# A gated conv and gMLP block on eight cores: the transposes of three norms, SIL and p by DMA on ScalarE's queue, and conv two chunks behind u

**Profiler page.** The page is one execution under the profiler, slowest core; times in us unless marked ns, Lnnn a source line. Parts: engine busy times, 40 slices in busy tenths (PEclk is TensorE's granted clock), DMA queues, the critical chain, the costliest instruction groups (busy, mean ns, idle before and its releaser), DMA issues.

```text
span 4860.2 us, 82167 instructions; the slowest of 8 cores (4815.9 to 4860.2 us)
## 1 busy us (share of the span) xinstructions
PE 4582.5 (94%) x27012; PEld 2363.0 (49%) x27012; DVE 2935.4 (60%) x4663; ACT 1905.2 (39%) x2866; POOL 1481.4 (30%) x2676
## 2 busy tenths in 40 slices
PE   4576999999999999999999999999999999999998
PEld 1332454545545454554545455454555545555553
DVE  3424557575665757566575665757566575756657
ACT  1123335253443535344353434425343452534434
POOL 5455413132231423213142331313223131322313
PEclk8787999999999999999999999999999999999999
DMA  8988795746546474654647465464645546464552
GB/s 234 278 266 239 212 238 176 231 170 209 182 154 219 165 227 165 208 193 144 223 161 232 161 197 207 147 217 173 229 159 180 213 145 223 169 228 167 163 213 100
DMA packets 209055, 950.00 MB, mean 195 GB/s; under 512 B 23424, under 2 KB 65536, under 8 KB 117888
## 3 DMA queue, kind: packets, MB, share of 16 engines
q1 hardware_dynamic: 171664, 910.86, 55.2%
q0 software_dynamic: 36976, 33.88, 4.2%
HBM read 869.45 MB, written 81.79 MB: 196 GB/s over the span
## 4 chain that ended last, share of the span: by engine, by line
PE 82%; DMA 9%; POOL 4%; issue 2%; DVE 1%; ACT 1%; SPq 1%; POOLq 0%; ACTq 0%; DVEq 0%
PE ps L396 76%; PE ps L477 4%; DMA arena<-arena 2%; POOL arena L1092 2%; DMA wscr<-arena 2%; PE ps L405 2%; DMA arena<-w_in 1%; DMA arena<-w_up 1%; POOL arena L1044 1%; POOL arena L1052 1%; DMA arena<-w_down 1%; PE ps L504 1%; DMA arena<-w_o 0%; DMA arena<-w_pg 0%; ACT arena L636 0%
## 5 line engine op out<-in xcount | busy, mean ns | idle before, releaser
L396 PE MATMUL ps<-arena 128*128 128x512 bf16 (+1 forms) x19712 | 4193.1, 374 | 178.2 <-POOL arena L1052 56.5
L396 PEld LDWEIGHTS ps<-arena 128*128 128x128 bf16 x19712 | 1921.4, 98 | 2331.2 <-issue 277.1
L939 DVE SCALAR_TENSOR_TENSOR arena<-ps,arena 128x511 f32<-128x511 f32 x704 | 524.3, 745 | 313.4 <-ACT arena L720 313.4
L1070 POOL TENSOR_SCALAR arena<-arena 128x1 f32<-128x1 f32 (+1 forms) x400 | 98.7, 247 | 1677.0 <-ACT arena L630 1407.4
L942 DVE SCALAR_TENSOR_TENSOR arena<-ps,arena 128x510 f32<-128x510 f32 x704 | 526.6, 748 | 75.4 <-DVE arena L939 2.8
L720 ACT ACTIVATE arena<-ps,arena 128x512 f32<-128x512 f32 x704 | 505.6, 765 | 21.9 <-PE ps L396 20.4
L1170 POOL TENSOR_TENSOR arena<-arena 128x512 bf16<-128x512 f32 x352 | 448.0, 1273 | 67.7 <-ACT arena L726 19.2
L726 ACT ACTIVATE arena<-arena 128x512 f32<-128x512 f32 x352 | 221.7, 630 | 593.6 <-POOL arena L1167 593.5
L630 ACT ACTIVATE arena<-arena 128x1024 bf16<-128x1024 f32 x256 | 270.0, 1055 | 383.1 <-DVE arena L927 228.0
L1167 POOL TENSOR_TENSOR arena<-arena 128x2 f32<-128x2 f32 x704 | 137.5, 196 | 768.1 <-DVE arena L942 767.4
L1092 POOL DMA_DIRECT2D arena<-arena x512 | 279.0, 553 | 271.5 <-DVE arena L851 262.3
(11 more groups left out here) (79 smaller groups left out, 2676.4 us busy)
## 6 DMA issues: line engine op xcount, KB each, us to landing
arena<-wscr SPq DMA_DIRECT2D x669, 1024.0 KB, 6.2
wscr<-arena SPq DMA_DIRECT2D x40, 1024.0 KB, 17.1
out<-arena SPq DMA_DIRECT2D x16, 2048.0 KB, 17.3
arena<-x SPq DMA_DIRECT2D x15, 2048.0 KB, 10.4
arena<-w_in SPq DMA_DIRECT2D x48, 512.0 KB, 7.1
arena<-wscr SPq DMA_DIRECT2D x30, 768.0 KB, 4.3
arena<-w_up SPq DMA_DIRECT2D x44, 512.0 KB, 6.6
arena<-arena POOLq DMA_DIRECT2D x512, 32.0 KB, 4.6
```

The source lines that it names most:

```text
L396: ins = e.matmul(o, lhsT=l, rhs=r, start=first and i == 0, stop=last and i == len(pairs) - 1)
L939: e.scalar_tensor_tensor(out=acc[:, 1:512], in0=bk[:, 0:511], scalar=cvcol(CV_FCW, 44 + jj), in1=acc[:, 1:512], op0=ALU.mult, op1=ALU.add) ...
```

**Old kernel.**

| | before |
|---|---|
| median of 3 executions | 4860.93 us (4860.82 to 5665.47) |
| the profiled execution: time / span | 4861.79 us / 4860.2 us |
| spans of the 8 cores | 4815.9 to 4860.2 us |
| TensorE busy (matmul) | 4582.5 us, 94% |
| VectorE / ScalarE / GpSimd busy | 60% / 39% / 30% |
| chain that ended last | PE 82%, DMA 9%, POOL 4% |
| mean granted TensorE clock, core 7 | 0.974 |
| DMA | 950.00 MB, mean 195 GB/s |

**Computes.**

```python
h = rmsnorm(x, g_mix)
u, v, a_b, gl_b, gate_a, gate_b = split(h @ w_in)          # six times 1024 columns
mix = einsum("gts,bnsgc->bntgc", tril(w_s), layernorm(gelu(v))) + b_s   # chunks of 128 tokens
y_a = (gelu(u) * mix) @ w_a_out
c = causal_dwconv31(a_b * sigmoid(gl_b), conv_b_w)
y_b = silu(layernorm(c)) @ w_b_out
x = x + (sigmoid(gate_a) * y_a + sigmoid(gate_b) * y_b) @ w_o
up = causal_dwconv3(rmsnorm(x, g_ffn) @ w_up, ffn_conv_w)  # 5632 columns
x = x + (gelu(up[:, :2816]) * up[:, 2816:]) @ w_down
x = x + rmsnorm(p @ w_ple, g_ple) * sigmoid(rmsnorm(x, g_pg) @ w_pg)
out = rmsnorm(x, g_final)
```

**Change tried.** The transposes of p, of SIL, of the second and third norm, and of the first norm from the second tile on leave TensorE. ScalarE's queue issues DMA transposes instead, 256 KB each for a norm or SIL and 64 KB for p, straight into HTA, HTB, SCT and PT; the copies out of PSUM go. SCT now holds tokens in the order (j n) instead of (n j), which VectorE undoes when it multiplies y by the gate. HBT's two buffers are freed by the transposes' semaphores HD1, HD2, HD3. The first eight groups of up, instead of six, are computed in two halves of 256 tokens. Conv's chunk c is issued after u's chunk c+2, on TensorE and on VectorE. The diff, with context lines left out and without the lists of semaphores:

```diff
 NSLOT = 6
-NSPLIT = 6
+NSPLIT = 8
+LAG = 2
...
             use(t, B_U + c // 4)
-            for m in range(36 * c, 36 * c + 36):
-                use(t, B_CONV + m // 32)
+            for cc in range(max(c - LAG, 0), c - LAG + 1 if c < 7 else 8):
+                for m in range(36 * cc, 36 * cc + 36):
+                    use(t, B_CONV + m // 32)
...
             def v_groups(t, ts):
-                e.wait_ge(S["h1"], 4 * t + ts + 1)
+                if t == 0:
+                    e.wait_ge(S["h1"], ts + 1)
+                else:
+                    e.wait_ge(HD1[ts], 16 * t)
...
-                e.wait_ge(S["pl"], 16 * (ti + 1))
-                b = take(("pT", ti), "pt", ti + 1)
-                pv = bank_bf(b).rearrange("p (c t) -> p c t", c=2)
-                for ts in range(4):
-                    for kc in range(2):
-                        ins = e.transpose(pv[:, kc, ts * 128:(ts + 1) * 128], PBF[:, ts, kc * 128:(kc + 1) * 128], IDENT)
-                ins.then_inc(S["pT"], 1)
...
                 cw = {}
+                def conv(c):
+                    i = 8 * ti + c
+                    if c == 0:
+                        e.wait_ge(S["gph"], ti // tps + 1 + ti)
+                    if c % 4 == 0:
+                        e.wait_ge(S["gp%d" % (c // 4)], 256 * (ti + 1))
+                    b = take(("cv", i), "co", i + 1)
+                    bv = bank(b).rearrange("p (j c) -> p j c", j=PH)
+                    for q in range(4):
+                        g = 4 * c + q
+                        for k in range(9):
+                            cb, mi = divmod(g * 9 + k, 32)
+                            if cb not in cw:
+                                cw[cb] = weights(ti, B_CONV + cb)
+                            ins = e.matmul(bv[:, :, 32 * q:32 * q + 32], lhsT=GP[:, g, 8 - k:136 - k],
+                                           rhs=cw[cb][:, mi, :].rearrange("p (j c) -> p j c", j=PH), start=(k == 0), stop=(k == 8))
+                        ins.then_inc(S["cv_mm"], 1)
...
                     ins.then_inc(S["mix_mm"], 1)
-                    if c == 0:
...
-                            ins = e.matmul(bv[:, :, 32 * q:32 * q + 32], lhsT=GP[:, g, 8 - k:136 - k],
-                                           rhs=cw[cb][:, mi, :].rearrange("p (j c) -> p j c", j=PH), start=(k == 0), stop=(k == 8))
-                        ins.then_inc(S["cv_mm"], 1)
+                    for cc in range(max(c - LAG, 0), c - LAG + 1 if c < 7 else 8):
+                        conv(cc)
...
                         if is_b and blk == 0:
-                            e.wait_ge(S["sil"], 4 * ti + 4)
-                            for c2 in range(4):
...
-                                        ins = e.transpose(pv[:, c, j, :], SIL[:, j, (2 * c2 + c) * 128:(2 * c2 + c + 1) * 128], IDENT)
-                                ins.then_inc(S["silT"], 1)
...
                                 if is_b:
-                                    e.wait_ge(S["sct_a"], 2 * ti + 2)
-                                    e.wait_ge(S["sct_d"], 2 * ti + 1)
+                                    e.wait_ge(S["silT"], 64 * ti + 64)
                                 group(bank(b), pairs[:6], last=False)
-                                if is_b:
-                                    e.wait_ge(S["sct_d"], 2 * ti + 2)
-                                else:
+                                if not is_b:
...
                             group(bank(b), pairs[half]).then_inc(S["wo_mm"], 1)
-                    if ts >= 2:
-                        transposes("2", 4 * ti + ts - 2, ts - 2)
                 we = weights(ti, B_PLE)
-                e.wait_ge(S["pt"], ti + 1)
+                e.wait_ge(S["pT"], 64 * ti + 64)
...
-                e.wait_ge(S["h2"], 4 * ti + 2)
+                e.wait_ge(HD2[0], 16 * ti + 16)
+                e.wait_ge(HD2[1], 16 * ti + 16)
                     group(bank(ub[g])[:, 0:256], up_pairs(g, 0, 256))
-                    if g in (3, 4):
-                        transposes("2", 4 * ti + g - 1, g - 1)
-                e.wait_ge(S["h2"], 4 * ti + 4)
+                e.wait_ge(HD2[2], 16 * ti + 16)
+                e.wait_ge(HD2[3], 16 * ti + 16)
...
                                   first=(k == 0), last=(k == 2)).then_inc(S["dn_mm"], 1)
-                        if ti + 1 < ntile and (half, k) in ((0, 2), (1, 0)):
-                            for ts in (2 * half, 2 * half + 1):
-                                transposes("1", 4 * ti + 4 + ts, ts)
                     v_groups(ti + 1, 1)
-                transposes("3", 4 * ti, 0)
-                transposes("3", 4 * ti + 1, 1)
                     v_groups(ti + 1, 2)
-                transposes("3", 4 * ti + 2, 2)
-                transposes("3", 4 * ti + 3, 3)
-                if ti + 1 < ntile:
                 for ts in range(4):
-                    e.wait_ge(S["h3"], 4 * ti + ts + 1)
+                    e.wait_ge(HD3[ts], 16 * ti + 16)
...
                 e.copy(out=ht[:, :, ts * 128:(ts + 1) * 128], in_=pv).then_inc(S["h" + k], 1)
+            def p_rows(t):
+                e.wait_ge(S["pl"], 16 * t + 16)
+                for ts in range(4):
+                    e.dma_start_transpose(out=PT[:, :, ts * 128:(ts + 1) * 128], in_=PBF[:, ts, :]).then_inc(S["pT"], 16)
...
                 v_gelu(0, ts)
+            p_rows(0)
                 xb = XBS[ti % 2]
-                e.wait_ge(S["pT"], ti + 1)
-                e.copy(out=PT, in_=bank_bf(bank_of["pT", ti]).rearrange("p (c t) -> p c t", c=2)).then_inc(S["pt"], 1)
...
                         if blk == 1 and not is_b:
-                            for j in range(PH):
-                                e.wait_ge(S["lnb"], 4 * ti + j + 1)
-                                e.activation(out=SIL[:, j, :], in_=CO[:, j, :], func=AF.Silu).then_inc(S["sil"], 1)
-                        if blk == 0 and is_b:
-                            for c2 in (0, 2):
-                                e.wait_ge(S["silT"], 4 * ti + c2 + 1)
-                                pv = bank_bf(bank_of["silT", 4 * ti + c2]).rearrange("p (c j n) -> p c j n", c=2, j=PH)
-                                e.copy(out=SCT[:, 2 * c2:2 * c2 + 2, :].rearrange("p c (n j) -> p c n j", j=PH),
-                                       in_=pv.rearrange("p c j n -> p c n j")).then_inc(S["sct_a"], 1)
+                            for j in range(PH + 1):
+                                if j < PH:
+                                    e.wait_ge(S["lnb"], 4 * ti + j + 1)
+                                    e.activation(out=SIL[:, j, :], in_=CO[:, j, :], func=AF.Silu).then_inc(S["sil"], 1)
+                                if j > 0:
+                                    e.wait_ge(S["sil"], 4 * ti + j)
+                                    e.dma_start_transpose(out=SCT[:, :, (j - 1) * 128:j * 128], in_=SIL[:, j - 1, :]).then_inc(S["silT"], 16)
...
                             e.activation(out=SG[:, m % 2, :], in_=bank(bank_of["gt", i]), func=AF.Sigmoid).then_inc(S["sg"], 1)
+                def rows2(ts):
+                    e.wait_ge(S["hb2"], 4 * ti + ts + 1)
+                    e.dma_start_transpose(out=HTB[:, :, ts * 128:(ts + 1) * 128], in_=HBT[ts % 2]).then_inc(HD2[ts], 16)
                     square(xb, ts, "2", 4 * ti + ts)
-                    if ts >= 2:
-                        to_ht("2", HTB, 4 * ti + ts - 2, ts - 2)
+                    if ts >= 1:
+                        rows2(ts - 1)
                         e.copy(out=PEN[:, ts, half * 512:(half + 1) * 512], in_=bank(bank_of["ple", i])).then_inc(S["pen"], 1)
-                to_ht("2", HTB, 4 * ti + 2, 2)
-                to_ht("2", HTB, 4 * ti + 3, 3)
+                    if ts == 1:
+                        rows2(3)
...
                     for ts in range(4):
-                        to_ht("1", HTA, 4 * ti + 4 + ts, ts)
+                        e.wait_ge(S["hb1"], 4 * ti + 5 + ts)
+                        e.dma_start_transpose(out=HTA[:, :, ts * 128:(ts + 1) * 128], in_=HBT[ts % 2]).then_inc(HD1[ts], 16)
+                    p_rows(ti + 1)
+                def rows3(ts):
+                    e.wait_ge(S["hb3"], 4 * ti + ts + 1)
+                    e.dma_start_transpose(out=HTB[:, :, ts * 128:(ts + 1) * 128], in_=HBT[ts % 2]).then_inc(HD3[ts], 16)
                     square(xb, ts, "3", 4 * ti + ts)
+                    if ts >= 2:
+                        rows3(ts - 2)
                     v_gelu(ti + 1, 1)
-                to_ht("3", HTB, 4 * ti, 0)
-                to_ht("3", HTB, 4 * ti + 1, 1)
+                rows3(2)
                     v_gelu(ti + 1, 2)
-                to_ht("3", HTB, 4 * ti + 2, 2)
-                to_ht("3", HTB, 4 * ti + 3, 3)
+                rows3(3)
...
-                if ts >= 2:
-                    e.wait_ge(S["tr" + k], i - 1)
-                elif k == "1":
-                    if i >= 4:
-                        e.wait_ge(S["tr2"], i - 1)
+                t = i // 4
```

(107 more changed lines are left out.)

**Predicted.** TensorE, working back to back, was taken to set the time: 4861 - 120 (transposes) - 30 (GP copies) - 6 (HTB wait) + 30 (second norm's latency) = 4735 us, range 4675 to 4840.

**After the run.** Change in run time: +10.2%.

The changed kernel is slower: 1.1017 of the kernel before, 95% interval 1.0858 to 1.1176. The medians of all executions are 5449.82 us (5373.17 to 5736.12, four executions) against 5150.11 us (4860.82 to 5665.47, four executions); in some executions of either kernel one die shows a lower granted clock, the ratio leaves these out. The profiled execution took 5373.17 us, against 4861.79 us before.

What follows compares the result with a forecast made beforehand.

Steps and rivals of the forecast that it cites:

- land after 3 to 5 us: DMA transposes: estimated 3 to 5 us for 256 KB, from a 512 KB load landing 3.7 us after its issue.
- several us of slack: Claim that SIL, p and the norms other than the second have several us of slack, except the last tile's third norm.
- the tight place: Second norm before up's second halves: last transpose lands near 2137 to 2139, needed near 2139; charged 2 us a tile, 30 us.
- a second wait: Second norm: its scales two and three also wait for the transposes that free their buffer.
- The prediction's sentence for the other side: Queued transposes take 8 us or more: norm two stalls 9 us a tile, SIL 3; about 4895 us; slower by over 2%: 0.15.
- 120 us of transposes: TensorE's stream: 7.6 us of transposes a tile, 122 us over 16 tiles, less 2 us for the first tile's norm.
- Conv two chunks behind u: Conv: GP copies get about 8 us more; of 36.5 us waiting after the first 900 us, 30 us saved.
- The 6 us that TensorE waited for HTB: Before up's second halves: the wait of 0.38 us a tile, about 6 us, goes or becomes another.
- the prediction's terms give 95: With only p, first and third norm on DMA: 65 us of transposes saved plus 30 us of waiting for GP copies.

**Why the prediction was wrong.**

The forecast was 4735 us, 2.6% faster; the kernel became 10.2% slower (interval 8.6% to 11.8%).

**The main cause.** SIL's four DMA transposes a tile run at the same time as the 2 MB store of the finished tile and the 1 MB weight loads of the output projections. In that company they land after a median of 22.9 us, their issue holds ScalarE's queue for up to 29.6 us each, and the gate sigmoids behind them in that queue leave PSUM full. TensorE waited 393.6 us for these sigmoids. With SIL's transposes alone put back on TensorE that wait was gone and the kernel took 1.0232 of the time before instead of 1.1017. With all transposes left on DMA and most of the store left out, it was 24.9 us and the landing 6.9 us; with the eight weight loads cut to 64 KB instead, 19.8 and 3.5 us.

**The step that failed.** The prediction said that, from a 512 KB load landing after 3.7 us, a 256 KB transpose would land after 3 to 5 us, and that SIL's had several us of slack. The size of a transfer was taken for its cost. Alone, the estimate was right: the fastest of SIL's transposes landed in 3.0 us in the kernels with the store or the weight loads cut. But a transpose of 256 KB is some 1,000 packets of about 250 bytes, and each took 0.170 us beside other traffic, against 0.018 us alone. In the trace before, the DMA engines were busy for 0.80 of their time in the conv stage (2000 to 2057 us) and 0.58 in the output projections (2057 to 2125 us), 0.84 in their first half, where SIL's transposes would fall; the forecast used none of it (the last two numbers of a line are DMA share and GB/s):

```profile
2000.00:2057.00 57.00, 56.00 (x498) 35.12 (x496) 31.95 (x39) 10.84 (x17) 18.93 (x35) 1.00 0.80 252
2057.00:2125.00 68.00, 68.00 (x346) 31.87 (x344) 36.41 (x50) 21.44 (x29) 4.84 (x13) 1.00 0.58 200
2057.00:2091.00 34.00, 34.00 (x177) 16.12 (x175) 18.90 (x26) 13.25 (x16) 3.36 (x9) 1.00 0.84 290
```

The Trainium skill, page "Advanced Engine Details and Errata", section "X-Bar Transpose (TRN2)", says that transpose DMAs on this chip are as fast as regular ones. The runs here don't bear that out. Alone, the last of SIL's transposes moved 283 to 289 GB/s (2613 to 2614.2 us in the changed kernel), where weights and store had moved 370 GB/s (2565 to 2574 us); the fastest 256 KB landed 3.0 us after its issue, and with weights and a store in flight the median was 22.9 us. The measurement decides.

**The queue that issues.** The prediction treated an issue as free for ScalarE. It takes 1.2 us when the DMA engines keep up and up to 29.6 us when they don't, in order with the engine's own work. With the four sigmoids put ahead of the transposes the kernel took 1.0737 instead of 1.1017, and TensorE then waited 259.0 us for the transposed data itself. So this order took away about a third of the wait; the other two thirds became a wait for the late landing. How much of them another order could save wasn't tried.

**The second norm.** Named as the tight place, with 2 us a tile charged; it cost 151.6 us of waiting, 9.5 us a tile, as its transposes landed after a median of 10.5 us and not after 3 to 5. (A scale that ends at 2132.5 us and 3 to 5 us give a landing at 2135.5 to 2137.5; the prediction wrote 2137 to 2139, which changes nothing here.) With it too put back on TensorE the time fell from 1.0232 to 0.993. The two buffers, in which the prediction saw a second wait, are not the reason: with SIL on TensorE and four of them TensorE waited 129.9 us instead of 126.6. What slows these transposes wasn't tested apart. The prediction's sentence for the other side had the right mechanism (8 us or more a transpose, norm two 9 us a tile) and this size, but gave SIL 3 us a tile where 24.6 were lost.

**What TensorE saves.** 120 us of transposes were to go, and they are gone from its stream, 2,144 of 2,176. Its busy time fell by 56.5 us only, about 64 us less than that, and the mean granted clock of the slowest core fell from 0.974 to 0.927. In the tile looked at the granted clock was 1.00 until TensorE stopped, 0.70 over the stop and 0.90 in the 55 us behind it. There 208 matmuls took 47.95 us, 0.231 us each, where 152 of the kernel before took 33.11 us, 0.218 each. So a stop costs more than its length: 2.6 us here, by estimate some 40 us in 16 tiles. The rest of the 64 us stays open. The stops can't be all of it: with SIL's and the second norm's transposes back on TensorE there were no such stops in the output projections, and the slowest core was still busy for 4585.0 us, 2.5 more than before, with 1,120 transposes fewer, which are worth 63 us.

**Conv two chunks behind u.** Right: the waits of conv for the GP copies fell from 54.2 to 4.0 us. But 14.1 us of waits for conv's weights came up in their place.

**The halves of up.** The 6 us that TensorE waited for HTB, the transposed second norm, were to go or become another wait; they became another, the second norm's above.

With only p's, the first and the third norm's transposes on DMA, and conv two chunks behind, the kernel was 0.7% faster (0.993, interval 0.9868 to 0.9991), some 34 us where the prediction's terms give 95. New waits took part of it, and the slowest core of the profiled execution ran at 0.961. The fastest executions, 4815.48 against 4876.86 us for the kernel before on the same chip, are 61 us apart. What lowers the clock of single cores stays open; in that execution of the kernel before, one core had 0.969 too.

**What to carry to other kernels.**

Before moving work to DMA, look at what the DMA engines do in that very stretch, and count packets, not bytes: a transpose in 250-byte packets beside large loads and stores took ten times as long a packet as alone. An engine that issues DMAs and also frees PSUM banks is stopped by its own queue when the DMA engines don't keep up, so its short, urgent work belongs ahead of the issues: that alone brought 1.1017 down to 1.0737. What TensorE does in 1.8 us, in a stretch with no spare DMA time, is cheap: the Trainium skill, page "VectorE: DVE Perf Modes", section "Rules for kernel authors", advises TensorE for a 128x128 transpose where a PSUM destination is acceptable, and the runs here agree for SIL (7.9% of the time) and the second norm (3.0%).

**What the runs showed of the hardware.**

- The issue of a 256 KB DMA transpose by ScalarE took 1.2 us at the least and 29.6 us at the most, and ScalarE's instructions behind it waited for it.
- A transpose packet took 0.018 us alone and 0.170 us beside weight loads. The slowing is mutual: the two 1 MB loads issued in that stretch landed after 29.9 us, against a median of 6.7 us, and all queues together moved 140 GB/s, against 355 in the 14 us ahead of it.
- Cutting either part of the other traffic was enough. Without most of the store the median landing of SIL's transposes was 6.9 us, with short weight loads 3.5 us, with both in full 22.9 us.
- More room for a DMA stream can make it later: four buffers instead of two raised the second norm's median landing from 9.9 to 13.9 us, and TensorE's wait for the copies behind it in ScalarE's queue from 26.3 to 70.0 us.
